# The RWKV scan of a two-block transformer on TensorE: products cut into column tiles of 64, products with a zero state and unused turns left out, one clearing, a scaling moved to ScalarE

## Chip, cores and metric

One core of a Trainium2 chip. The metric is the device time of one launch in microseconds (us). The kernel before took 2490.39 us, the median of three runs (2482.72 to 2494.51). All arithmetic named here is in float32.

## What is computed

The reference runs two transformer blocks over 256 context and 256 latent tokens: feed-forward layers, a first mixer, a second block with an RWKV-7 mixer beside latent attention, then experts, grouped attention and experts again. The change touches the RWKV scan alone. Cut to it:

```python
def wkv7_scan(state0, r, w, k, v, a_vec, b_vec, reverse):
    def step(S, inp):
        r_t, w_t, k_t, v_t, a_t, b_t = inp
        sa = jnp.einsum('bhij,bhj->bhi', S, a_t)
        S = (S * w_t[:, :, None, :] + sa[..., None] * b_t[:, :, None, :]
             + v_t[..., None] * k_t[:, :, None, :])
        return S, jnp.einsum('bhij,bhj->bhi', S, r_t)
...
    zero = jnp.zeros((B, RW_HEADS, RW_HEAD_DIM, RW_HEAD_DIM), jnp.float32)
    y_c, states_c = rwkv_scans(r_c, v_c, dirs_c, (zero, zero))
    y_l, _ = rwkv_scans(r_l, v_l, dirs_l, states_c)
```

There are 8 heads of width 64 and two directions, forwards and backwards. The scan over the context starts from a zero state, and the state after the latent tokens is not used.

## The kernel before, in words

The scan is class `Rwkv` (L2449). It works in blocks of 128 tokens. A **unit** is one block, one pair of heads `j` (two heads of 64 fill the 128 partitions) and one direction `d`; there are 4 blocks (`step` 0 to 3), 4 pairs and 2 directions, so 32 units, in the order of `todo` (L2502): all eight units of step 0, then step 1, and so on. Unit n continues the state of unit n - 8.

What a unit does, with the names of the tiles in brackets:

- ScalarE (ACT, `unit_act` L2921) takes exponentials of the summed log decays (`EI`, `EB`), helped by three columns in `sm`. VectorE (DVE, `unit_dve` L2968) multiplies them into the queries (`RA`) and the keys (`KB`, two halves q = 0, 1, which lie in the same memory as `XX`).
- **mm** (`mm_pe` L2898): for each half q the scores of both heads, `KB[b, q]` against `RA[b]`, 64 rows and 256 moving columns each. DVE masks them into `MM` with copy_predicated (`masks` L2979). GpSimd (POOL, `unit_pool` L3050) has cleared that `MM` beforehand (L3056); ACT copies two of its 64x64 blocks to `MC`.
- **levels** i = 0 to 6: a triangular matrix is inverted by doubling. A level is a product t, an ACT copy of it to `T1`, a product xx, and a DVE addition x into `XX`. POOL prepares the masked matrix `ML` of each level (two SBUF inputs, L3065). These products are on blocks of 64 rows and 64 columns; except in the last level the two blocks on the diagonal of the array are used.
- **kbt**: two TensorE transposes of the keys, copied to `KBt` by ACT.
- **wu0** (`wu0_pe` L2909): the state product and `MM` against the values `v`; **wu1**: the inverse `XF` against that; **y**: the state product and, in `out`'s right half, the keys against the values; **st**: the rest of the state's update; **uv**: four products of 128 rows and 64 columns that finish the output. DVE scales the state ahead of use (`ts`, L2998), and after **st** adds two 64x64 blocks to it and scales it again (`end`).

The order on every engine is written out by hand. `run` (L2693) starts a unit every 5 rounds, each round has four slots, and a unit's generator says `to(round, slot)` ahead of each piece, so that four or five units are under way, oldest first within a slot. `NS` = 4 sets of buffers take turns: unit n uses set n mod 4, so even sets always have direction 0 and odd ones direction 1. PSUM banks go round seven in turn; the eighth holds `out`.

In every 5 rounds TensorE (PE) meets, in this order: small level products; kbt; wu0 of an older unit; small products; mm for q = 0; y; wu1; small products; mm for q = 1; small products; st; uv. A row such as `ps<-rwRA,rwXX` names the moving tile first and the stationary one second; `64*128` are the rows and columns of the array that are used, and a float32 product leaves two instructions, so a row of x4 is two products. Set 0 lies in the tile `rwa`, others in `rwXX`, `rwRA` and so on; `rwWU` also holds `MC` and `ML`, `rwT` and `nv` hold `T1` and `EI`.

Of the kernel before, what the change touches and what calls it, by code (L numbers as in the profile page):

```python
# [2448 lines left out]
class Rwkv:  # L2449
# [18 lines left out]
    def late(self, st):  # L2468
# [7 lines left out]
        with ExitStack() as s1:  # L2476
# [8 lines left out]
                    T1=[P, 2, 64], sm=[P, 3])  # L2485
# [15 lines left out]
        self.IC = self.A[:, at + 384:at + 448]  # L2501
        self.todo = [(step, d, j) for step in range(4) for j in range(4) for d in range(2)]  # L2502
# [109 lines left out]
    def act(self, e):  # L2612
# [20 lines left out]
        S.meet(e, a, "prep")  # L2633
        self.run(e, self.unit_act, self.close_act)
# [174 lines left out]
    def unit_pe(self, e, n, step, d, j, B):  # L2809
# [11 lines left out]
        for i, li in self.levels():  # L2821
            r = 4 + 2 * i if i else 5
            if i == 6:
                yield from to(r, 0)
                self.wu0_pe(e, n, RA, MM, state, v)
# [17 lines left out]
            if i == 0:  # L2843
# [4 lines left out]
                for q in range(2):  # L2848
                    ins = e.transpose(ps[:, q * P:(q + 1) * P], KB[:, q, :], g.C("ident"))
# [34 lines left out]
        for hh in range(2):  # L2884
            ins = e.matmul(ps[:, hh * 64:(hh + 1) * 64], XF[:, hh, :], WU[:, 0, hh * 64:(hh + 1) * 64], True, True)
# [4 lines left out]
        if step < 3:  # L2890
            e.matmul(out[:, P:2 * P], KBt[:, 0, :], u, False, True).then_inc(*p.up(("st", n)))
# [17 lines left out]
    def wu0_pe(self, e, n, RA, MM, state, v):  # L2909
# [4 lines left out]
        e.wait_ge(*S.dve.at(("ts", n)))  # L2914
        e.wait_ge(*S.dve.at(("mk", n, 1)))
        e.matmul(ps[:, 0:P], RA[:, 0:P], state, True, False)
        for hh in range(2):
            ins = e.matmul(ps[:, hh * 64:(hh + 1) * 64], MM[:, hh, 256:384], v[:, hh * 64:(hh + 1) * 64], False, hh == 1)
        ins.then_inc(*p.up(("wu0", n)))

    def unit_act(self, e, n, step, d, j, B):  # L2921
# [4 lines left out]
        EB, EI, KBt, T1, WU, sm = (B[k] for k in ("EB", "EI", "KBt", "T1", "WU", "sm"))  # L2926
# [24 lines left out]
        e.activation(KBt[:, :, :], two(g.banks.of(("kbt", n))[:, 0:256]), ACT.Copy).then_inc(*a.up(("kbt", n)))  # L2951
        g.banks.done(("kbt", n), a.now())
# [15 lines left out]
    def unit_dve(self, e, n, step, d, j, B):  # L2968
# [4 lines left out]
        EB, EI, RA, KB, MM, ML, XX, XF, sm = (B[k] for k in ("EB", "EI", "RA", "KB", "MM", "ML", "XX", "XF", "sm"))  # L2973
# [23 lines left out]
        yield from to(3, 2)  # L2997
        e.tensor_scalar(state, state, sm[:, 1:2], None, MUL).then_inc(*v.up(("ts", n)))  # L2998
# [5 lines left out]
        e.wait_ge(*S.pe.at(("kbt", n)))  # L3004
# [22 lines left out]
        if step < 3:  # L3027
# [22 lines left out]
    def unit_pool(self, e, n, step, d, j, B):  # L3050
        g, o, S = self.g, self.S.pool, self.S
        MM, MC, ML = B["MM"], B["MC"], B["ML"]
# [1253 lines left out]
```

## Time and profile before

| | us |
|---|---|
| runs, median (lowest to highest) | 2490.39 (2482.72 to 2494.51) |
| the profiled execution, its own time | 2495.53 |
| its span in the trace | 2493.8 |
| PE busy in it | 2294.9 (92%) |
| DVE / ACT / POOL busy | 1775.2 / 1051.8 / 339.1 |
| mean granted clock of TensorE | 0.966 |

The span is what the trace covers of the profiled execution; some 2 us lie around it. Busy shares are averages over many stages; the scan lies at about 1352 to 1703 us of the span. The views used below are the busy times by stretch (`windows`), the timeline of one engine (start, duration of a group of instructions, the engine, line, operation and tiles, and in square brackets the engine's idle time before the group and what released it), and the instructions on one tile.

### The profile page before, as it was taken

The page shows a single profiled execution, that of the slowest core. Times are in us where ns is not written, and L with a number is a line of the kernel's source. Part 1 is how long each engine was busy: PE and PEld are TensorE (multiplying, and loading weights), DVE is VectorE, ACT ScalarE, POOL GpSimd, SP SyncE. Part 2 cuts the span into 40 slices and gives each one's busy share as a digit, 9 for nine tenths or more (in the row PEclk, how much of TensorE's full clock was granted, in tenths as well). Part 3 has the DMA queues.
Part 4 walks back from the last instruction along what each step waited for, and adds up shares of the span by engine and source line. Part 5 has one row for each costly group of instructions (what it writes and reads, how often), then busy time and mean ns, then how long its engine had stood idle before and what let it go on. Part 6 is the DMA issues. An engine that isn't in the chain of part 4 may idle for free.

```text
span 2493.8 us, 38600 instructions
## 1 busy us (share of the span) xinstructions
PE 2294.9 (92%) x14854; PEld 1690.2 (68%) x14854; DVE 1775.2 (71%) x3451; ACT 1051.8 (42%) x2069; POOL 339.1 (14%) x534
## 2 busy tenths in 40 slices
PE   7999998899999799899999999999899998998997
PEld 3778876645887699744454677774677775667775
DVE  5986887587837888725757777774788875748995
ACT  4222222234231444422234344442577763446884
POOL 0111110100000111000201333330121210001220
PEclk9999999999999999999998999999899999999998
DMA  8565652432226488411011000001389982126995
GB/s 333 205 235 205 227 201 102 166 111 92 92 85 219 168 286 284 158 59 68 34 43 43 2 3 3 3 2 43 129 313 342 327 292 98 51 85 215 338 340 196
DMA packets 114919, 386.46 MB, mean 155 GB/s; under 512 B 20144, under 2 KB 22320, under 8 KB 114480
## 3 DMA queue, kind: packets, MB, share of 16 engines
q1 hardware_dynamic: 76496, 275.81, 31.2%
q0 software_dynamic: 34848, 95.47, 11.2%
q10 hardware_dynamic: 3392, 12.72, 1.3%
q8 instruction: 118, 1.93, 0.3%
q14 instruction: 65, 0.53, 0.1%
HBM read 389.16 MB, written 26.21 MB: 167 GB/s over the span
## 4 chain that ended last, share of the span: by engine, by line
PE 37%; DVE 12%; DMA 9%; ACT 5%; issue 3%; POOL 1%; DVEq 0%; ACTq 0%; SPq 0%; POOLq 0%
PE ps L144 35%; DMA RG<-in_w 7%; DVE moe0wl L156 2%; PE ps L147 2%; DVE moe1wl L156 2%; DMA AR<-in_a 1%; DVE f2wl L156 1%; ACT moe0wh L153 1%; DVE acc L164 1%; ACT moe1wh L153 1%; DVE H L164 1%; ACT f2wh L153 1%; DMA moe0back<-moe_outs 0%; DVE X L164 0%; POOL rwWU L156 0%
## 5 line engine op out<-in xcount | busy, mean ns | idle before, releaser
L144 PE MATMUL ps<-H,RG 128*128 128x256 f32 (+2 forms) x1088 | 357.8, 490 | 14.0 <-ACT H L153 14.0
L164 DVE SCALAR_TENSOR_TENSOR acc<-AR,cs,acc 128x512 f32<-128x512 f32 x420 | 295.5, 748 | 43.0 <-DMA AR<-in_a 39.7
L144 PEld LDWEIGHTS ps<-H,RG 128*128 128x128 f32 (+1 forms) x1088 | 205.5, 193 | 150.0 <-issue 132.8
L156 DVE TENSOR_TENSOR moe0wl<-RG,moe0wh 128x1024 fp32r<-128x1024 f32 x144 | 173.8, 1222 | 44.9 <-ACT moe0wh L153 38.3
L153 ACT ACTIVATE moe0wh<-RG 128x1024 fp32r<-128x1024 f32 x144 | 151.0, 1060 | 77.2 <-DMA RG<-in_w 45.8
L203 POOL DMA_DIRECT2D AR<-in_a x152 | 81.1, 534 | 670.0 <-DVE acc L164 580.3
L156 DVE TENSOR_TENSOR moe1wl<-RG,moe1wh 128x1024 fp32r<-128x1024 f32 x120 | 144.6, 1222 | 22.3 <-ACT moe1wh L153 18.9
L153 ACT ACTIVATE moe1wh<-RG 128x1024 fp32r<-128x1024 f32 x120 | 126.0, 1060 | 45.7 <-DMA RG<-in_w 27.5
L144 PE MATMUL ps<-f1hh,f1wh 128*128 128x512 f32 x352 | 140.2, 398 | 4.8 <-DVE f1hl L156 4.8
L144 PE MATMUL ps<-f1hh,f1wl 128*128 128x512 f32 x352 | 137.9, 392 | 0.0
L144 PE MATMUL ps<-f1hl,f1wh 128*128 128x512 f32 x352 | 137.9, 392 | 0.0
L153 ACT ACTIVATE f1wh<-RG 128x1024 fp32r<-128x1024 f32 x66 | 69.5, 1059 | 150.8 <-PE ps L144 150.8
L144 PE MATMUL ps<-f2hh,f2wh 128*128 128x256 f32 x352 | 102.9, 292 | 13.4 <-DVE f2wl L156 8.3
L144 PE MATMUL ps<-f2hl,f2wh 128*128 128x256 f32 x352 | 100.9, 287 | 0.0
L144 PE MATMUL ps<-f2hh,f2wl 128*128 128x256 f32 x352 | 100.7, 286 | 0.0
L156 DVE TENSOR_TENSOR f1wl<-RG,f1wh 128x1024 fp32r<-128x1024 f32 x66 | 80.4, 1221 | 22.4 <-ACT f1wh L153 19.7
L144 PE MATMUL ps<-moe0wh,moe0xh 128*128 128x512 f32 x184 | 79.0, 429 | 9.6 <-DVE moe0wl L156 9.4
L156 DVE TENSOR_TENSOR f2wl<-RG,f2wh 128x1024 fp32r<-128x1024 f32 x66 | 80.4, 1221 | 9.8 <-ACT f2wh L153 9.5
L156 DVE TENSOR_TENSOR rwXX<-rwXX,ps 128x256 f32<-128x256 f32 (+1 forms) x120 | 47.3, 394 | 52.5 <-PE ps L144 51.7
L153 ACT ACTIVATE f2wh<-RG 128x1024 fp32r<-128x1024 f32 x66 | 68.2, 1053 | 38.9 <-PE ps L144 38.9
L144 PE MATMUL ps<-rwa 64*64 64x64 f32 (+3 forms) x1228 | 77.2, 241 | 7.5 <-POOL rwa L156 4.4
L144 PEld LDWEIGHTS ps<-f1hh,f1wh 128*128 128x128 f32 x352 | 66.5, 189 | 24.3 <-DVE f1hl L156 6.1
(637 smaller groups left out, 5688.7 us busy)
## 6 DMA issues: line engine op xcount, KB each, us to landing
RG<-in_w SPq DMA_DIRECT2D x524, 512.0 KB, 4.9
AR<-in_a POOLq DMA_DIRECT2D x152, 512.0 KB, 4.0
moe0back<-moe_outs ACTq DMA_DIRECT2D x4, 1024.0 KB, 9.0
CT<-in_consts ACTq DMA_DIRECT2D x1, 2546.0 KB, 14.1
X<-in_x ACTq DMA_DIRECT2D x1, 2048.0 KB, 12.0
moe_rows<-moe0ht POOLq DMA_DIRECT2D x4, 512.0 KB, 5.3
moe1back<-moe_outs ACTq DMA_DIRECT2D x2, 1024.0 KB, 5.8
X<-in_ctx ACTq DMA_DIRECT2D x1, 1024.0 KB, 5.5
```

Of the source, the lines that this page charges most:

```text
L144: return Silent() if self.e is None else self.e.matmul(out, lhs, rhs, start=start, stop=stop, skip_group_check=True)
L147: return Silent() if self.e is None else self.e.transpose(out, x, ident)
L153: return Silent() if self.e is None else self.e.activation(out, x, f, **k)
L156: return Silent() if self.e is None else self.e.tensor_tensor(out, a, b, op)
L164: return Silent() if self.e is None else self.e.scalar_tensor_tensor(out=out, in0=a, scalar=s, in1=b, op0=op0, op1=op1)
L203: return Silent() if self.e is None else self.e.dma_start(out, src)
```

## The change

Column tiles: mm, wu0, wu1, the state products, the keys' turns and the state update are each written as two products with 64 stationary columns, `both` = columns 0 to 63 and 64 to 127. The keys' turns become ordinary products with the identity instead of transposes, and are left out in step 3, whose state nobody uses. In step 0 the products with the zero state, and the scaling of that state, are left out. The state update yields only the two diagonal 64x64 blocks. POOL clears `MM` of all four sets once before the scan, no longer in each unit. The small columns `sm` of all units are made before the scan by six ACT instructions; ACT, not DVE, does the scaling `ts`, at another slot.

```diff
@@ act(), ahead of the scan
+        for d in range(2):
+            at = 63 if d == 0 else 64
+            mc = self.CU[d].rearrange("p j (c n) -> p j c n", n=P)[:, :, :, at]
+            e.activation(self.sm[:, d, 0, :, :], mc, ACT.Copy, scale=self.DECAY).then_inc(*a.up())
+            e.activation(self.sm[:, d, 2, :, :], mc, ACT.Copy, scale=-self.DECAY).then_inc(*a.up())
+            e.activation(self.sm[:, d, 1, :, :], mc, ACT.Exp, scale=-self.DECAY).then_inc(*a.up("sm"))
@@ pool(), ahead of the scan
+        for B in self.sets:
+            e.memset(B["MM"][:, :, :], 0.0).then_inc(*o.up("zeros"))
@@ unit_pe
-            if i == 0:
+            if i == 0 and step == 3:
+                yield from to(r, 2)
+            elif i == 0:
...
                 for q in range(2):
-                    ins = e.transpose(ps[:, q * P:(q + 1) * P], KB[:, q, :], g.C("ident"))
+                    for b in both:
+                        ins = e.matmul(ps[b, q * P:(q + 1) * P], KB[:, q, b], g.C("ident"), True, True)
...
-        e.wait_ge(*S.dve.at(("ts", n)))
-        e.matmul(out[:, 0:P], state, RA[:, P:2 * P], True, False)
+        if step:
+            e.wait_ge(*S.act.at(("ts", n)))
+            for b in both:
+                e.matmul(out[b, 0:P], state[:, b], RA[:, P:2 * P], True, False)
         if step < 3:
             e.wait_ge(*S.act.at(("kbt", n)))
-            e.matmul(out[:, P:2 * P], KBt[:, 1, :], v, False, False)
+            for b in both:
+                e.matmul(out[b, P:P + 64], KBt[:, 1, b], v[:, b], step == 0, False)
...
         for hh in range(2):
-            ins = e.matmul(ps[:, hh * 64:(hh + 1) * 64], XF[:, hh, :], WU[:, 0, hh * 64:(hh + 1) * 64], True, True)
+            for b in both:
+                ins = e.matmul(ps[b, hh * 64:(hh + 1) * 64], XF[:, hh, b], WU[:, 0, hh * 64:(hh + 1) * 64], True, True)
...
         if step < 3:
-            e.matmul(out[:, P:2 * P], KBt[:, 0, :], u, False, True).then_inc(*p.up(("st", n)))
+            for b in both:
+                ins = e.matmul(out[b, P:P + 64], KBt[:, 0, b], u[:, b], False, True)
+            ins.then_inc(*p.up(("st", n)))
@@ mm_pe
-        for hh, b in enumerate((slice(0, 64), slice(64, 128))):
-            e.matmul(got[hh][:, 0:256], KB[b, q, :], RA[b, :], True, True).then_inc(*p.up(("mm", n, q, hh)))
+        both = (slice(0, 64), slice(64, 128))
+        for c in both:
+            for hh, b in enumerate(both):
+                ins = e.matmul(got[hh][c, 0:256], KB[b, q, c], RA[b, :], True, True)
+                if c is both[1]:
+                    ins.then_inc(*p.up(("mm", n, q, hh)))
@@ wu0_pe
-        e.matmul(ps[:, 0:P], RA[:, 0:P], state, True, False)
+        if step:
+            e.wait_ge(*S.act.at(("ts", n)))
+            for b in both:
+                e.matmul(ps[b, 0:P], RA[:, b], state, True, False)
         for hh in range(2):
-            ins = e.matmul(ps[:, hh * 64:(hh + 1) * 64], MM[:, hh, 256:384], v[:, hh * 64:(hh + 1) * 64], False, hh == 1)
+            for b in both:
+                ins = e.matmul(ps[b, hh * 64:(hh + 1) * 64], MM[:, hh, 256 + b.start:256 + b.stop], v[:, both[hh]], not step, True)
@@ unit_act
-        e.activation(sm[:, 0:1], mc, ACT.Copy, scale=self.DECAY).then_inc(*a.up())
-        e.activation(sm[:, 2:3], mc, ACT.Copy, scale=-self.DECAY).then_inc(*a.up())
-        e.activation(sm[:, 1:2], mc, ACT.Exp, scale=-self.DECAY).then_inc(*a.up())
-        e.wait_ge(*a.now())
+        e.wait_ge(*a.at("sm"))
...
+        yield from to(4, 2)
+        if step:
+            e.wait_ge(*S.dve.at(("end", n - 8)))
+            e.activation(state, state, ACT.Copy, scale=sm[:, 1:2]).then_inc(*a.up(("ts", n)))
@@ unit_dve
-                e.wait_ge(*S.pool.at(("mz", n)))
+                e.wait_ge(*S.pool.at("zeros"))
...
-        yield from to(3, 2)
-        e.tensor_scalar(state, state, sm[:, 1:2], None, MUL).then_inc(*v.up(("ts", n)))
...
-            e.wait_ge(*S.pe.at(("kbt", n)))
+            if step < 3:
+                e.wait_ge(*S.pe.at(("kbt", n)))
@@ unit_pool
-        yield from to(1, 1)
-        if n >= self.NS:
-            e.wait_ge(*S.pe.at(("y", n - self.NS)))
-        e.memset(MM[:, :, :], 0.0).then_inc(*o.up(("mz", n)))
```

## Rows read from the trace of the kernel before

**Rows 1.** Timeline of PE: mm (q = 0) of units 14 and 31.

```profile
1504.57 0.70 PE L144 MATMUL ps<-rwRA,rwXX 64*128 64x256 f32 x4
...
1669.91 0.70 PE L144 MATMUL ps<-rwRA,rwXX 64*128 64x256 f32 x4 [0.36 <-DVE rwXX L156]
```

**Rows 2.** Stretches: length; busy PE, PEld, DVE, ACT, POOL (instructions); clock, DMA share, GB/s.

```profile
1400.00:1670.00 270.00, 255.94 (x4759) 209.99 (x4757) 197.69 (x637) 118.87 (x478) 98.11 (x196) 1.00 0.01 3
...
1499.06:1504.40 5.34, 4.90 (x104) 4.22 (x106) 5.02 (x17) 2.65 (x12) 1.86 (x4) 1.00 0.01 3
1504.40:1508.68 4.28, 4.28 (x74) 3.35 (x70) 2.21 (x8) 1.50 (x7) 1.63 (x4) 1.00 0.02 4
```

**Rows 3.** Timeline of PE, the first part of that period.

```profile
1501.02 0.44 PE L147 MATMUL ps<-CT,rwXX 128*128 128x128 f32 x2
1501.30 0.39 PE L144 MATMUL ps<-rwst,rwRA 128*128 128x128 f32 x2
1501.52 0.56 PE L144 MATMUL ps<-rwvk,rwMM 128*128 128x64 f32 x4
1502.01 0.27 PE L144 MATMUL ps<-rwXX,rwMM 64*64 64x64 f32 x1
...
1503.14 0.27 PE L144 MATMUL ps<-rwXX,rwWU 64*64 64x64 f32 x2 [0.44 <-POOL rwWU L156]
...
1503.55 0.45 PE L144 MATMUL ps<-rwa 64*64 64x64 f32 x8
```

**Rows 4.** Timeline of PE, the second part of that period, and st.

```profile
1505.20 0.49 PE L144 MATMUL ps<-rwRA,rwst 128*128 128x128 f32 x2
...
1505.75 0.56 PE L144 MATMUL ps<-rwWU,rwXF 128*128 128x64 f32 x4
1506.23 0.68 PE L144 MATMUL ps<-rwa 64*64 64x64 f32 x16
...
1507.08 0.70 PE L144 MATMUL ps<-rwRA,rwXX 64*128 64x256 f32 x4
1507.71 0.45 PE L144 MATMUL ps<-rwa 64*64 64x64 f32 x8
1507.99 0.40 PE L144 MATMUL ps<-rwXX,rwT 64*64 64x64 f32 x8
1508.23 0.40 PE L144 MATMUL ps<-rwT,rwXX 64*64 64x64 f32 x8
1508.56 0.49 PE L144 MATMUL ps<-rwWU,rwKBt 128*128 128x128 f32 x2
1508.98 0.44 PE L144 MATMUL ps<-rwMM,rwWU 128*64 128x128 f32 x4
```

**Rows 5.** Timeline of DVE, the same period: RA, the first key half, one addition.

```profile
1503.09 0.46 DVE L164 SCALAR_TENSOR_TENSOR rwRA<-rwkk,rwEB 128x128 f32<-128x128 f32 x1
...
1504.11 0.29 DVE L156 TENSOR_TENSOR rwXX<-rwbb,rwT 128x128 f32<-128x128 f32 x1
...
1506.96 0.42 DVE L156 TENSOR_TENSOR rwa<-rwa,ps 128x256 f32<-128x256 f32 x1 [0.89 <-PE ps L144]
```

**Rows 6.** Timeline of POOL, the same period.

```profile
1502.95 0.45 POOL L156 TENSOR_TENSOR rwa<-rwa 128x128 f32<-128x128 f32 x1
1503.35 0.95 POOL L182 MEMSET rwMM<- 128x1024 f32 x1
...
1504.68 0.45 POOL L156 TENSOR_TENSOR rwa<-rwa 128x128 f32<-128x128 f32 x1
```

**Rows 7.** Instructions on the state's tile, the scaling ts (durations in ns: least, median, most).

```profile
L161 DVE TENSOR_SCALAR rwst<-rwst,rwsm x21: 470/474/479, 1401.5 to 1662.2; 128x128 f32<-128x128 f32 x21
```

**Rows 8.** Timeline of ACT: the three small columns of one unit.

```profile
1508.51 0.39 ACT L153 ACTIVATE rwsm<-H 128x1 f32<-128x1 f32 x3
```

**Rows 9.** Start of the scan: POOL's first clearing, DVE's first masks.

```profile
1355.86 0.95 POOL L182 MEMSET rwa<- 128x1024 f32 x1
...
1364.88 0.77 DVE L176 COPY_PREDICATED rwa<-CT,ps 128x256 f32<-128x256 uint32 x2
```

More of the change, by code:

```diff
@@ L2484, in late @@
         size = dict(EB=[P, 129], RA=[P, 256], KBt=[P, 2, P], MM=[P, 2, 512], WU=[P, 2, P], XF=[P, 2, P], XX=[P, 2, 2, 64],
-                    T1=[P, 2, 64], sm=[P, 3])
+                    T1=[P, 2, 64])
         self.sets, at = [{}], 0
@@ L2501, in late @@
         self.IC = self.A[:, at + 384:at + 448]
+        self.sm = g.sb(st, "rwsm", [P, 2, 3, 4, 4])
         self.todo = [(step, d, j) for step in range(4) for j in range(4) for d in range(2)]
@@ L2824, in unit_pe @@
                 yield from to(r, 0)
-                self.wu0_pe(e, n, RA, MM, state, v)
+                self.wu0_pe(e, n, step, RA, MM, state, v)
             yield from to(r, 1)
@@ L2905, in mm_pe, with wu0_pe @@
         e.wait_ge(*S.dve.at(("kb", n, q)))
-        for hh, b in enumerate((slice(0, 64), slice(64, 128))):
-            e.matmul(got[hh][:, 0:256], KB[b, q, :], RA[b, :], True, True).then_inc(*p.up(("mm", n, q, hh)))
-    def wu0_pe(self, e, n, RA, MM, state, v):
+        both = (slice(0, 64), slice(64, 128))
[4 more added lines that the diff above has]
+                    ins.then_inc(*p.up(("mm", n, q, hh)))
+    def wu0_pe(self, e, n, step, RA, MM, state, v):
         g, p, S = self.g, self.S.pe, self.S
@@ L2913, in wu0_pe @@
             e.wait_ge(*tok)
-        e.wait_ge(*S.dve.at(("ts", n)))
         e.wait_ge(*S.dve.at(("mk", n, 1)))
-        e.matmul(ps[:, 0:P], RA[:, 0:P], state, True, False)
+        both = (slice(0, 64), slice(64, 128))
+        if step:
+            e.wait_ge(*S.act.at(("ts", n)))
+            for b in both:
+                e.matmul(ps[b, 0:P], RA[:, b], state, True, False)
         for hh in range(2):
-            ins = e.matmul(ps[:, hh * 64:(hh + 1) * 64], MM[:, hh, 256:384], v[:, hh * 64:(hh + 1) * 64], False, hh == 1)
+            for b in both:
+                ins = e.matmul(ps[b, hh * 64:(hh + 1) * 64], MM[:, hh, 256 + b.start:256 + b.stop], v[:, both[hh]], not step, True)
         ins.then_inc(*p.up(("wu0", n)))
@@ L2925, in unit_act @@
         mc = cu[:, 63:64] if d == 0 else cu[:, 64:65]
-        EB, EI, KBt, T1, WU, sm = (B[k] for k in ("EB", "EI", "KBt", "T1", "WU", "sm"))
+        EB, EI, KBt, T1, WU = (B[k] for k in ("EB", "EI", "KBt", "T1", "WU"))
+        sm = self.sm[:, d, :, j, ch]
+        state = self.ST[:, d, j, :]
         src, dst = self.halves(d)
@@ L2948, in unit_act @@
             e.activation(B["MC"][b, :, :], B["MM"][b, :, b], ACT.Copy).then_inc(*a.up(("mc", n)))
+        yield from to(4, 2)
+        if step:
+            e.wait_ge(*S.dve.at(("end", n - 8)))
+            e.activation(state, state, ACT.Copy, scale=sm[:, 1:2]).then_inc(*a.up(("ts", n)))
         yield from to(5, 2)
-        e.wait_ge(*S.pe.at(("kbt", n)))
-        e.activation(KBt[:, :, :], two(g.banks.of(("kbt", n))[:, 0:256]), ACT.Copy).then_inc(*a.up(("kbt", n)))
-        g.banks.done(("kbt", n), a.now())
+        if step < 3:
+            e.wait_ge(*S.pe.at(("kbt", n)))
+            e.activation(KBt[:, :, :], two(g.banks.of(("kbt", n))[:, 0:256]), ACT.Copy).then_inc(*a.up(("kbt", n)))
+            g.banks.done(("kbt", n), a.now())
         for i, li in self.levels()[1:]:
@@ L2972, in unit_dve @@
         mc = cu[:, 63:64] if d == 0 else cu[:, 64:65]
-        EB, EI, RA, KB, MM, ML, XX, XF, sm = (B[k] for k in ("EB", "EI", "RA", "KB", "MM", "ML", "XX", "XF", "sm"))
+        EB, EI, RA, KB, MM, ML, XX, XF = (B[k] for k in ("EB", "EI", "RA", "KB", "MM", "ML", "XX", "XF"))
         src, dst = self.halves(d)
@@ L3003, in unit_dve @@
         e.wait_ge(*S.pool.at(("ml", n, 0)))
-        e.wait_ge(*S.pe.at(("kbt", n)))
+        if step < 3:
+            e.wait_ge(*S.pe.at(("kbt", n)))
         e.tensor_tensor(XX[:, 1, :, :], ML[:, :, :], one, ADD).then_inc(*v.up())
@@ L3030, in unit_dve @@
             e.wait_ge(*S.pe.at(("y", n)))
-            e.wait_ge(*v.at(("ts", n)))
+            if step:
+                e.wait_ge(*S.act.at(("ts", n)))
             for lo in (0, 64):
                 q = slice(lo, lo + 64)
-                e.tensor_tensor(state[q, q], state[q, q], g.banks.of(("y", n))[q, P + lo:P + lo + 64], ADD).then_inc(*v.up())
+                e.tensor_tensor(state[q, q], state[q, q], g.banks.of(("y", n))[q, P:P + 64], ADD).then_inc(*v.up())
             e.wait_ge(*v.now())
@@ L3051, in unit_pool @@
         g, o, S = self.g, self.S.pool, self.S
[L3052 removed]
+        MC, ML = B["MC"], B["ML"]
         to = self.clock()
[L3054 to L3057 removed]
         for i, li in self.levels()[:-1]:
```

1 line of the change is left out of this document (removed).

## The prediction, written before the changed kernel ran

> **What bounds the kernel now.** I read the timeline of TensorE first, to find the beat of the scan. The first score product of unit 14 starts at 1504.57 us, that of unit 31 at 1669.91 [rows 1]: 165.34 us for 17 units, 9.73 each. The 32 units start one after another; without the first three and the one at the end there are 28 such periods, and 0.1 us in each is 2.8 us of the kernel. Next the busy times by stretch: from 1400 to 1670 us PE is busy 255.94 of 270, at the full clock (granted 1.00, the 2.4 GHz level) [rows 2]. That looks bound by PE, but the two parts of one period say more. From 1504.40 to 1508.68 PE has no idle moment and DVE works 2.21 of 4.28 us. From 1499.06 to 1504.40 it is the other way round: DVE works 5.02 of 5.34 us, its 17 instructions one behind the other (mask, state update, level additions, RA, first key half), and PE has idle time [rows 2]. Its one long gap there, 0.44 us, is ended by a POOL product [rows 3], which by the code waits for DVE's addition of the level before. So the period, 9.62 us here, is two chains end to end: a **DVE half** of about 5.4 us, from the last small product of a unit's level 2 to the first key half, and a **PE half** of about 4.2 us, from mm (q = 0) back to level 2. Only what leaves the PE half shortens the period.
>
> **Prices on PE.** Eight small instructions take 0.24 us (1507.99 to 1508.23), four on each of two tiles: 0.06 us each on its tile. From 1508.23 to 1508.56 a group of eight takes 0.33: where the shape changes, 0.09 us pass before the next weight load [rows 4]; between groups of one shape there is no such gap. Two instructions of 128 moving columns take 0.22 us (1501.30 to 1501.52) [rows 3], 0.11 each. Four of 128 rows and 64 moving columns take 0.49 us until the next shape [rows 3], as if they moved 128: I read that as the load of 128 stationary columns. Do column tiles run side by side? Four instructions on two tiles of 64 columns span 0.44 us, less than the 0.49 of two on the full array [rows 4], and the small ones of the levels overlap on two tiles as well. I take full overlap; no row shows four 64x64 tiles at once, and the other end, one after another, is the slower rival below.
>
> **The PE half, part by part** (start to start, in [rows 1, 4]).
> - mm, q = 0: 0.09 of gap and 0.63 (load 0.11, twice 256 columns at 0.21, gap 0.09). Afterwards it has the shape of its neighbours: 0.43 and one gap, 0.52. Saved 0.20.
> - y: 0.55 (load 0.11, state 0.22, keys 0.22). Afterwards 0.06 + 0.22 + 0.11 = 0.39. Saved 0.16, and another 0.22 for the eight units of step 0, without the state product.
> - wu1: 0.48; afterwards four per tile at 0.06 and a gap, 0.33. Saved 0.15.
> - mm, q = 1: gap 0.09, 0.63, and a load of 0.04 (1507.71 to 1507.99 instead of 0.24); afterwards 0.43. Saved 0.33.
>
> Together 0.84. What is late next: level 4's product starts at 1506.23 and DVE's addition to it ends at 1507.38 [rows 4, 5], 0.68 after the product's 0.47 us; only t of level 2 and mm (q = 1) lie between, then 0.67 long, and with the signal some 0.05 us are waited for. That leaves 0.79.
>
> **The DVE half.** kbt turns from 0.28 us into two pairs of products, 0.43 and a load of 0.06, as an estimate; wu0's 0.71 (1501.30 to 1502.01) becomes 0.22 + 0.23 + 0.09 [rows 3]; st, 0.42, becomes 0.17 and shares its shape with uv, whose load goes too, some 0.31 less [rows 4]. Sum on PE: about 0.27 less. I cost it at nothing: DVE's 5.02 us cover it, and PE's gap of 0.44 grows. Without that cover the 0.27 would count. Leaving out kbt in step 3 and wu0's state product in step 0 lies under the same cover.
>
> **DVE, ACT, POOL.** The scaling ts (0.47 us [rows 7]) leaves DVE in the PE half, where DVE idles 2.07 us [rows 2]: nothing. On ACT it replaces three columns of 0.39 us together [rows 8]; one instruction costs between a third and twice that, and ACT is busy about 4.2 of 9.6 us in the period [rows 2]: nothing. It waits for the state of eight units earlier, some 77 us ago, so nothing queues behind it; its reader wu0 comes twelve rounds later. The clearing (0.95 us [rows 6]) leaves POOL, busy 3.5 of 9.6. But two products queue behind it, and they now come earlier. The second of them ran from 1504.68 [rows 6], after the first key half (1504.11 for 0.29 us, beside the clearing and not slowed by it). Beside a POOL product RA took 0.46 us and ended at 1503.55, 0.15 after the product [rows 5, 6]. The level product that the second POOL product waits for ends at 1504.00 [rows 3], so POOL would start it at about 1504.1 and could hold the key half until 1504.7 (0.45 + 0.15 later): between nothing and 0.28 us at the end of the DVE half. I take the middle, 0.15, as the two start within 0.02 us of each other. So 0.64 a period, and 0.86 in step 0.
>
> The Trainium skill bears on just this: SBUF — State Buffer, Who interferes with whom, says that a DVE instruction with two SBUF inputs contends with a GpSimd instruction that reads SBUF, not with one that only writes, and that whichever issues first blocks the other wholly. By that rule the removed clearing harmed nobody and the products that move up do; if they win each time, the sum below would be 18 us. The key half and RA in the trace (0.29 against 0.46 us) agree with it.
>
> **Ends.** Ahead of the scan ACT makes six small instructions, by [rows 8] 0.8 us, and POOL clears four sets, 3.8 us from 1355.86 instead of 0.95; DVE's first masks come at 1364.88 [rows 9], so 5 us of cover are left: nothing. Units 0 to 2 and the three periods after 1669.91 change in parts only: 0 to 5 us, I take 2.
>
> **Sum.** 20 periods at 0.64 and 8 with a step 0 output at 0.86: 12.8 + 6.9 + 2 = 22 us. The profiled execution took 2495.5 us, so 2473.5 of its kind; it lies 5.1 over the median of the runs, 2490.4, and against that I predict 2468 us.
>
> **Rivals.**
> - *POOL always wins*: the key half loses 0.28, so 0.51 a period and 0.73 in step 0: 10.2 + 5.8 + 2 = 18 us, 2472. For: RA's 0.46. Against: the start times nearly tie. Chance 0.20.
> - *PE bounds everywhere*: the 0.27 of the DVE half count too and the key half isn't hit: 1.06 a period, 1.28 in step 0, 33 us, 2457. For: 95% busy over the scan. Against: 5.02 of 5.34 us on DVE. Chance 0.09.
> - *The PE half gets a chain of its own*: xx of level 4, DVE's addition, t of level 5, and masks that return the PSUM banks. The first has no slack left, the banks about 1 us. If 0.4 a period is waited there, 0.24 stays: 7 us, 2483. Against: DVE's 2.1 us of idle time in that half. Chance 0.14.
> - *Slower: column tiles on the same rows don't overlap*. mm takes 0.86 a half (q = 0: 0.23 more, q = 1: 0.09), y 0.71 (0.16 more), wu1 0.06 more: 0.54 in the PE half; kbt 0.92 and wu0 about 1.0 add 0.9 to the DVE half, less 0.2 of st and 0.44 of PE's gap: 0.26. 0.8 a period, 22 us, 2512. It decides below about 40% of overlap (0.54 of 1.38). Against: the four instructions in 0.44 us. With a TensorE clock that falls to its lower level in the longer gaps as the other way to get there (1.00 in both halves now), chance 0.06.
>
> **How the numbers follow.** The forecast has 0.51. The range 2455 to 2484 takes in the first three rivals and leaves out the slower one and the tails. 0.5%, about what a measurement of this kernel can tell from no change, is 12.5 us: forecast, POOL and PE everywhere are faster, 0.80; the chain in the PE half is the same, 0.14; slower 0.06.
>
> **What would show it.** Right: score products of 64x64 that follow small ones without a gap, some 0.43 us long; a period of 8.9 to 9.1 us, shorter while step 0's outputs are made; PE's gap ahead of level 1's product grown from 0.44 to about 0.7, still ended by POOL; no longer DVE in the first part. Wrong: a period near 9.6 with new gaps in the PE half, score products of 0.86, or a PE without its gap. The key half tells POOL's share: 0.29 us long or 0.45 and more.

## The result, and the profile after

The changed kernel took 2454.14 us (median of six runs, 2449.69 to 2464.47); the kernel before, in the same comparison, 2485.04 (six runs, 2475.51 to 2494.51). The ratio is 0.9871 with a 95% interval of 0.9836 to 0.9906: 31 us less, between 23 and 41. The forecast was 2468 in 2455 to 2484, so the time lies 0.9 us below the range: faster, as forecast, and by more.

The scan itself can be timed more sharply than the whole. mm (q = 0) of unit 3 starts at 1399.02 us and that of unit 31 at 1646.34, 247.3 us apart; in the kernel before it was 271.2. This "unit 3 to 31" is the measure of every run below. To see where it went, each period is cut at the two places that rows show directly: the start of mm (q = 0), and the start of level 2's addition on DVE. From mm to the addition is the PE half, from there to the next mm the DVE half. (The prediction's stretches part 0.17 us earlier, at the end of the first key half, and its sum gives the 0.09 of gap ahead of mm to the PE half.) The kernel before has 4.11 + 5.51 = 9.62 us in every period from unit 3 to unit 27. The busy times by stretch of the changed kernel, with the columns of [rows 2], show the whole and the two halves around unit 16's mm:

```profile
1400.00:1640.00 240.00, 219.97 (x5352) 179.60 (x5348) 181.58 (x595) 109.50 (x401) 73.25 (x164) 1.00 0.01 3
1506.48:1511.77 5.29, 4.69 (x120) 4.13 (x121) 4.94 (x17) 2.62 (x10) 1.67 (x5) 1.00 0.01 3
1511.77:1515.28 3.51, 3.51 (x90) 2.66 (x88) 1.73 (x5) 1.44 (x6) 1.02 (x3) 1.00 0.00 0
```

The clock stays at the full level. The PE half is 3.51 to 3.56 us now, 3.34 while step 0's outputs are made; the DVE half mostly 5.18 to 5.32. Periods are 8.5 to 8.6 us while step 0's outputs are made, then 8.7 to 8.85, and in 3 of the 25 from unit 3 to unit 28 9.17; the last four, in which step 3 has less to do, are 8.3 to 9.7, where the kernel before had 8.9 to 10.9. So both halves became shorter; the prediction had only the PE half shorter, and the DVE half a little longer.

The timeline of PE through that period answers to [rows 3, 4]: kbt, level 1's product, mm, y (two rows), wu1, the next small product, mm for q = 1, level 5's product, st.

```profile
1508.16 0.66 PE L144 MATMUL ps<-CT,rwXX 128*64 128x128 f32 x8
...
1510.49 0.27 PE L144 MATMUL ps<-rwXX,rwWU 64*64 64x64 f32 x2 [0.60 <-DVE rwXX L156]
...
1511.77 0.66 PE L144 MATMUL ps<-rwa 64*64 64x256 f32 x8
1512.36 0.44 PE L144 MATMUL ps<-rwRA,rwst 128*64 128x128 f32 x4
1512.63 0.28 PE L144 MATMUL ps<-rwvk,rwKBt 128*64 128x64 f32 x4
1512.74 0.40 PE L144 MATMUL ps<-rwWU,rwXF 128*64 128x64 f32 x8
1513.08 0.45 PE L144 MATMUL ps<-rwXX,rwT 64*64 64x64 f32 x8
...
1513.71 0.43 PE L144 MATMUL ps<-rwa 64*64 64x256 f32 x1
...
1514.33 0.45 PE L144 MATMUL ps<-rwXX,rwWU 64*64 64x64 f32 x8
...
1515.17 0.34 PE L144 MATMUL ps<-rwWU,rwKBt 128*64 128x64 f32 x4
```

The eight instructions of a 64x64 score product take 0.59 us to the next shape: four tiles at once do overlap. y takes 0.38 (0.55 before), wu1 0.34 (0.48). PE's gap ahead of level 1's product grew from 0.44 to 0.60.

The timelines of DVE and POOL in the same period answer to [rows 5, 6]. DVE: level 2's addition, masks, the state's update, then level 0's addition (1509.45), the output, level 3's addition, and the first key half; then the additions of level 4 and, a period later, level 2.

```profile
1506.48 0.42 DVE L156 TENSOR_TENSOR rwXX<-rwXX,ps 128x256 f32<-128x256 f32 x1 [1.05 <-PE ps L144]
1506.82 0.77 DVE L176 COPY_PREDICATED rwMM<-CT,ps 128x256 f32<-128x256 uint32 x2
1507.48 0.46 DVE L156 TENSOR_TENSOR rwst<-rwst,ps 64x64 f32<-64x64 f32 x2
...
1509.45 0.29 DVE L156 TENSOR_TENSOR rwXX<-ps,rwa 128x128 f32<-128x128 f32 x1
1509.78 0.29 DVE L156 TENSOR_TENSOR rwk<-rwk,ps 128x128 f32<-128x128 f32 x1
1509.98 0.42 DVE L156 TENSOR_TENSOR rwXX<-rwXX,ps 128x256 f32<-128x256 f32 x1
...
1511.42 0.29 DVE L156 TENSOR_TENSOR rwa<-rwbb,rwa 128x128 f32<-128x128 f32 x1
...
1513.81 0.42 DVE L156 TENSOR_TENSOR rwXX<-rwXX,ps 128x256 f32<-128x256 f32 x1 [0.47 <-PE ps L144]
...
1515.28 0.42 DVE L156 TENSOR_TENSOR rwXX<-rwXX,ps 128x256 f32<-128x256 f32 x1 [1.05 <-PE ps L144]
```

```profile
1509.89 0.46 POOL L156 TENSOR_TENSOR rwWU<-rwWU,nv 128x128 f32<-128x128 f32 x1 [3.31 <-DVE rwXX L156]
1510.30 0.41 POOL L156 TENSOR_TENSOR rwWU<-rwWU,rwa 128x128 f32<-128x128 f32 x1
...
1511.43 0.55 POOL L156 TENSOR_TENSOR rwWU<-rwWU,rwa 128x128 f32<-128x128 f32 x1
```

Read together they show the chain of the DVE half: level 2's addition, masks, state, level 0's addition (2.97 us after the start), POOL's product (3.41), whose end at 1510.35 lets PE start level 1's product 0.14 later (4.01), and two levels later mm (5.29). The gap of 0.60 is labelled with a DVE addition, but the product starts 0.14 us after the end of POOL's product here, and did so before (POOL's product below ends at 1503.00, level 1's product starts at 1503.14 [rows 3]): with several semaphores in one wait the view names the latest it finds, and the same distance in both kernels tells which one it is.

Now the same stations in the kernel before, first DVE, then PE and POOL:

```profile
1499.06 0.42 DVE L156 TENSOR_TENSOR rwa<-rwa,ps 128x256 f32<-128x256 f32 x1 [0.90 <-PE ps L144]
1499.39 0.77 DVE L176 COPY_PREDICATED rwMM<-CT,ps 128x256 f32<-128x256 uint32 x2
1500.13 0.47 DVE L156 TENSOR_TENSOR rwst<-rwst,ps 64x64 f32<-64x64 f32 x2
...
1502.11 0.29 DVE L156 TENSOR_TENSOR rwXX<-ps,rwa 128x128 f32<-128x128 f32 x1
1502.43 0.29 DVE L156 TENSOR_TENSOR rwk<-rwk,ps 128x128 f32<-128x128 f32 x1
1502.75 0.42 DVE L156 TENSOR_TENSOR rwa<-rwa,ps 128x256 f32<-128x256 f32 x1
```

```profile
1499.62 0.39 PE L144 MATMUL ps<-rwMM,rwvk 128*64 128x128 f32 x4
```

```profile
1502.54 0.46 POOL L156 TENSOR_TENSOR rwWU<-rwWU,nv 128x128 f32<-128x128 f32 x1 [3.63 <-PE ps L144]
```

The stations lie 3.05, 3.48, 4.08 and 5.51 us after level 2's addition. The first 0.08 of the difference arises between masks and state: 0.74 us from start to start before, 0.66 after. No idle time is shown in either, but uv, for which the state's update waits, ended at 1500.01 before and the update started 0.12 later. Neighbouring rows of DVE overlap: the masks' row ends 0.11 us after the update's start in the changed kernel and 0.03 before, so that a wait of 0.08 leaves no idle time to show. The same is seen between the output and level 3's addition, 0.32 us apart before and 0.20 after. So "17 instructions one behind the other" contained waits for PE. The other 0.14 arise between level 1's product and mm, 1.43 us before and 1.28 after (the gap of 0.09, and mm starting while the last small products still run).

### The profile page after: what moved, and what is told of

The parts are those of the page before. It is cut to its first block, busy times and chain, and to the rows that moved or that the text cites. A ratio compares the mean times of both kernels' runs of the same rounds, so it can differ in the third digit from the quotient of the medians.

```text
span 2462.6 us, 40033 instructions
## 1 busy us (share of the span) xinstructions
PE 2260.7 (92%) x15654; PEld 1656.0 (67%) x15654; DVE 1762.1 (72%) x3419; ACT 1044.9 (42%) x1995; POOL 316.8 (13%) x506
## 3 DMA queue, kind: packets, MB, share of 16 engines
q1 hardware_dynamic: 76496, 275.81, 31.5%
## 4 chain that ended last, share of the span: by engine, by line
PE 34%; DVE 14%; DMA 9%; ACT 4%; issue 3%; POOL 0%; DVEq 0%; ACTq 0%; SPq 0%; POOLq 0%
PE ps L144 33%; DMA RG<-in_w 7%; DVE moe0wl L156 2%; DVE moe1wl L156 2%; PE ps L147 2%; DMA AR<-in_a 1%; DVE rwXX L156 1%; DVE f2wl L156 1%; ACT moe0wh L153 1%; DVE acc L164 1%; ACT moe1wh L153 1%; DVE H L164 1%; DMA moe0back<-moe_outs 0%; DVE rwa L156 0%; ACT f2wh L153 0%
## 5 line engine op out<-in xcount | busy, mean ns | idle before, releaser
L144 PE MATMUL ps<-rwa 64*64 64x64 f32 (+1 forms) x1336 | 73.9, 243 | 8.4 <-DVE rwXX L156 2.9
L144 PEld LDWEIGHTS ps<-f2hh,f2wh 128*128 128x128 f32 x352 | 68.7, 195 | 18.1 <-issue 15.1
```

What stands on the lines that cost most here:

```text
L144: return Silent() if self.e is None else self.e.matmul(out, lhs, rhs, start=start, stop=stop, skip_group_check=True)
```

## The experiments

| run | time, us | ratio (interval) | unit 3 to 31, us | PE half, DVE half after step 0, us |
|---|---|---|---|---|
| before | 2485.04 | 1 | 271.2 | 4.10, 5.49 |
| changed | 2454.14 | 0.9871 (0.9836 to 0.9906) | 247.3 | 3.53, 5.21 |
| after_again | 2455.88 | 0.9891 (0.9865 to 0.9917) | 247.5 | 3.53, 5.21 |
| mm_only | 2476.39 | 0.9962 (0.9945 to 0.9979) | 260.5 | 3.84, 5.35 |
| mm_undone | 2469.88 | 0.9955 (0.9939 to 0.9971) | 258.6 | 3.78, 5.40 |
| masks_early | 2453.20 | 0.9880 (0.9856 to 0.9904) | 242.3 | 3.53, 5.04 |
| clear_back | 2454.38 | 0.9882 (0.9864 to 0.9900) | 246.5 | 3.54, 5.24 |
| ts_back | 2461.98 | 0.9905 (0.9887 to 0.9924) | 247.5 | 3.53, 5.22 |
| kbt_twice | 2469.68 | 0.9946 (0.9927 to 0.9966) | 252.9 | 3.53, 5.41 |
| masks_out | 2455.57 | 0.9891 (0.9874 to 0.9907) | 242.1 | 3.53, 5.04 |
| wu0_back | 2465.59 | 0.9910 (0.9890 to 0.9930) | 249.6 | 3.5, 5.2 to 5.6 |
| wu1_back | 2469.69 | 0.9928 (0.9911 to 0.9945) | 257.4 | 3.89, 5.21 |
| mm1_half | 2460.48 | 0.9897 (0.9876 to 0.9917) | 248.6 | 3.53, 5.2 |
| state_late | 2477.97 | 0.9963 (0.9950 to 0.9977) | 260.2 | 3.51, 5.8 to 5.9 |
| dve_half_only | 2484.96 | 0.9986 (0.9967 to 1.0005) | 272.3 | 4.11, 5.43 |
| before_again | 2480.55 | one run | 271.1 | 4.10, 5.50 |

The kernel before had medians of 2483.1, 2483.5, 2489.2 and 2488.5 us (20, 12, 14 and 17 runs) in the four comparisons. The halves are means over units 11 to 27; the occasional long periods (9.17 us in the changed kernel) are left out of most. Under each edit stands what was expected of it before it ran.

**after_again**, the changed kernel once more.

> The changed kernel once more, nothing edited. Theory A (the gain lies in the scan, in its PE half): from the first score product of unit 3 to that of unit 31 it takes 247 us again (271 before), the whole scan is some 26 us shorter, and what lies outside the scan differs from the kernel before by no more than 3 us either way, so 23 to 29 us under the kernel before. Rival B (the change also makes the stages after the scan faster, as the first profile with its 31 us shows): 29 to 33 us under it again, and the extra 5 us in the same places after the scan.

247.5 us again: the gain in the scan repeats to 0.2 us while the whole varies by 18.7 from run to run.

**mm_only**, the kernel before with the score products in column tiles, and **mm_undone**, the changed kernel without them.

```diff
-        for hh, b in enumerate((slice(0, 64), slice(64, 128))):
-            e.matmul(got[hh][:, 0:256], KB[b, q, :], RA[b, :], True, True)
+        for c in both:
+            for hh, b in enumerate(both):
+                e.matmul(got[hh][c, 0:256], KB[b, q, c], RA[b, :], True, True)
```

> The kernel before with one part of the change: the score products in four tiles of 64x64. Theory A: 0.20 and 0.33 us of the PE half go, less some 0.05 that DVE's addition of level 4 then keeps PE waiting, so a period of 9.1 to 9.15 instead of 9.62 and 13 to 15 us less than the kernel before. Rival (the gaps at a change of shape stay, or four tiles don't run side by side): a period above 9.4, under 6 us.

> The changed kernel with the score products back on 64 rows and 128 columns. Theory A: the period grows from 8.6 to 8.8 by 0.5 to 0.55, so 14 to 15 us more than the changed kernel, 10 to 14 less than the kernel before. Rival (most of the gain comes from wu0, wu1, y and st): under 6 us more than the changed kernel.

The scores alone give 10.7 us of the scan, 0.38 a period; taken out of the changed kernel they cost 11.1, 0.40. Some 0.25 of it lies in the PE half and the rest in the DVE half, at whose end mm starts earlier. The prediction had 0.48 for them (0.53 less the 0.05 waited). The other edits give the rest, 13 us.

**masks_early**, the second pair of masks ahead of level 2's addition, out of the DVE half.

```diff
-        yield from to(4, 2)
+        yield from to(4, 0)
         masks(1)
```

> The changed kernel with one thing moved on DVE alone: the masks of the second key half, two copy_predicated of 0.33 to 0.43 us, stand ahead of the addition of level 2 instead of behind it, where DVE idles for about 1 us. No work is added or removed on any engine. Theory A (DVE's chain bounds the first half of the period): the DVE half gets 0.35 to 0.65 us shorter and PE's gap of 0.6 us ahead of level 1's product shrinks by as much, 10 to 17 us less than the changed kernel. Rival B (PE bounds the whole period, its gap being only the other side of a full engine): within 3 us of the changed kernel.

5 us, for 0.66 us of DVE's work taken out of the half. The timeline of DVE says why so little: level 2's addition, the state's update, level 0's addition.

```profile
1501.28 0.42 DVE L156 TENSOR_TENSOR rwXX<-rwXX,ps 128x256 f32<-128x256 f32 x1
1502.07 0.47 DVE L156 TENSOR_TENSOR rwst<-rwst,ps 64x64 f32<-64x64 f32 x2 [0.36 <-PE ps L144]
...
1504.06 0.29 DVE L156 TENSOR_TENSOR rwa<-ps,rwa 128x128 f32<-128x128 f32 x1
```

The update now waits 0.36 us for PE. Level 0's addition comes 2.78 us after level 2's instead of 2.97, and the half is shorter by just that. The half is neither DVE's work nor PE's: it is a chain that goes back and forth. This kernel has a scan 5 us shorter than the changed one, but over the whole the two can't be told apart (2453.2 and 2455.9 us in one comparison).

**masks_out**, the same with the output's copy or addition moved from behind level 0's addition to a later slot.

```diff
-            yield from to(21, 0)
+            yield from to(22, 2)
```

> The changed kernel with the second pair of masks issued ahead of level 2's addition (as in the run masks_early, 242.3 us from unit 3 to 31) and the output's copy or addition moved from behind level 0's addition to DVE's idle time ahead of level 1's addition. Theory A (DVE's chain from level 2's addition to the first key half is the bound of that half, now shortened by 0.3 us more): 0.15 to 0.3 us a period less than masks_early, 234 to 238 us from unit 3 to 31, PE's gap ahead of level 1's product down from 0.41 to under 0.2. Rival B (PE's own work or the wait for the y products, 0.36 us ahead of the state's addition, is by now the bound): 242 us as in masks_early, and the freed 0.3 us turn up as idle time of DVE. Rival C: the y bank, which this copy frees, comes back later and the next unit's y products wait: 2 to 6 us slower than masks_early.

242.1 us: rival B, nothing gained for 0.3 us of DVE's work. The output stands behind level 0's addition, and the chain leaves DVE there.

**clear_back**, POOL's clearing in every unit again (its wait, its memset and the waits on it as in the kernel before).

> The changed kernel with POOL's clearing of MM put back into each unit (and not done once ahead of the scan). Theory A (the prediction's: the DVE half is DVE's own chain, and POOL's products that moved up can only hold the key half): with the clearing back, the key half is 0.29 us long again and the score product's start for unit 3 to 31 takes the 247.4 us of the changed kernel or up to 4 us less; total 0 to -4 us against it. Rival B (the clearing itself was on the path, since PE's long gap ahead of level 1's product was ended by POOL): the products come later, PE's gap grows, 0.1 to 0.3 us a period are lost, 3 to 8 us slower, and this is where the gain beyond the forecast came from.

0.8 to 0.9 us less from unit 3 to 31, 0.03 a period; the key half takes 0.29 us again where it took 0.58, and those three periods fall from 9.17 to about 8.9. Theory A, at the small end: the POOL products that moved up cost next to nothing.

**ts_back**, the scaling on DVE again, in the slot before `masks(1)`.

> The changed kernel with the scaling of the state back on DVE (0.47 us in each of the 24 units that have a state), between the score masks of the PE half. Theory A (DVE idles over 2 us in the PE half, the prediction costs the move at nothing): unit 3 to 31 takes 247.4 us, within 2 us. Rival B (the addition of level 4, for which PE already waits some 0.15 us, comes later by what of the 0.47 us stands in front of it): 0.2 to 0.4 us in each of 24 units, 5 to 10 us slower; the move to ACT would then be a part of the gain that the forecast left out.

The halves and 247.5 us stay: the move to ACT is worth nothing, as forecast. On the whole time the interval overlaps that of the changed kernel.

**kbt_twice**, the keys' turns issued twice.

```diff
-                for q in range(2):
+                for q in (0, 1, 0, 1):
```

> The changed kernel with the key transposes issued twice to the same PSUM region: four more products of 128 moving columns on two column tiles, about 0.43 us more of PE in the DVE half of 24 units. Theory A (DVE's chain covers PE there; PE's gap ahead of level 1's product is 0.56 to 0.60 us): the gap shrinks to some 0.15 us, unit 3 to 31 takes 247.4 to 250 us. Rival B (PE bounds both halves): 24 times 0.43, 10 us slower.

Neither: 5.5 us, 0.26 for each of the 21 periods from unit 3 on that hold a doubled kbt. First PE's doubled group, then DVE:

```profile
1502.87 1.09 PE L144 MATMUL ps<-CT,rwXX 128*64 128x128 f32 x16
```

```profile
1504.08 0.29 DVE L156 TENSOR_TENSOR rwXX<-rwWU,rwa 128x128 f32<-128x128 f32 x1 [0.27 <-PE ps L144]
```

The addition that overwrites the keys' memory waits for kbt, and stands ahead of level 0's addition. Of the 0.43 us more on PE 0.17 are covered, because DVE reaches that addition only then; the rest comes through. PE's gap of 0.60 behind it was no cover for work ahead of it. From unit 24 on, in step 3, where kbt is left out, the periods are those of the changed kernel. The whole time rose by more than the scan's 5.5 us; its runs spread from 2462 to 2479, and where the rest went was not followed up.

**wu0_back**, wu0 on the full array.

```diff
-            for b in both:
-                e.matmul(ps[b, 0:P], RA[:, b], state, True, False)
+            e.matmul(ps[:, 0:P], RA[:, 0:P], state, True, False)
...
-            for b in both:
-                ins = e.matmul(ps[b, ...], MM[:, hh, 256 + b.start:256 + b.stop], ...)
+            ins = e.matmul(ps[:, ...], MM[:, hh, 256:384], ...)
```

> The changed kernel with wu0's products on the full array again (two of 64 and one of 128 moving columns on 128x128 instead of column tiles; the zero state's product stays left out). wu0 lies in the DVE half, where the prediction costed 0.17 us less of PE work at nothing. In the changed kernel the DVE half (start of level 2's addition to the start of the next mm, q = 0) takes 5.21 us and the PE half 3.53 (3.34 while step 0's outputs are made). Theory A, from the runs so far (the DVE half is a chain of hand-overs, in which an addition of DVE waits for the products behind wu0): the DVE half becomes 5.30 to 5.40, the PE half stays, unit 3 to 31 takes 250 to 252.5 us. Rival (the prediction's: DVE's own instructions cover it): both halves and 247.4 us unchanged.

2.2 us, 0.08 a period: just short of theory A's range, but not by its way. Level 3's addition comes 0.3 us later, but it stands behind level 0's addition, and POOL's product still starts 3.41 us after level 2's. What is lost is lost in the key half: from unit 3 to 28 it takes 0.50 to 0.58 us in 10 periods, in the changed kernel in 3. It now comes just behind a POOL product. DVE and POOL ahead of unit 16's mm:

```profile
1509.22 0.51 DVE L156 TENSOR_TENSOR rwa<-rwbb,rwa 128x128 f32<-128x128 f32 x1
```

```profile
1509.16 0.41 POOL L156 TENSOR_TENSOR rwWU<-rwWU,rwa 128x128 f32<-128x128 f32 x1
```

**wu1_back**, wu1 on the full array.

```diff
-            for b in both:
-                ins = e.matmul(ps[b, ...], XF[:, hh, b], WU[:, 0, ...], True, True)
+            ins = e.matmul(ps[:, ...], XF[:, hh, :], WU[:, 0, ...], True, True)
```

> The changed kernel with wu1's products on the full array again. wu1 lies in the PE half, ahead of the level 4 product; the prediction priced it at 0.15 us a period. Theory A (it stands ahead of the chain level 4 product, addition, level 5 product, so no wait hides it): the PE half 3.68 instead of 3.53, the DVE half unchanged, unit 3 to 31 about 251.5 us. Rival (the PE half has slack at this place): 247.4 us.

The PE half grows by 0.36 us, not 0.15; 10 us in all. PE's timeline, the second row of y, wu1, the next:

```profile
1513.59 0.28 PE L144 MATMUL ps<-rwvk,rwKBt 128*64 128x64 f32 x4
1513.81 0.66 PE L144 MATMUL ps<-rwWU,rwXF 128*128 128x64 f32 x4
1514.40 0.45 PE L144 MATMUL ps<-rwXX,rwT 64*64 64x64 f32 x8
```

From start to start 0.22 and 0.59, against 0.11 and 0.34 in the changed kernel: alone among column tiles, wu1 brings a second change of shape with it, 0.11 us ahead of it, which it did not have between y and wu1 of the kernel before. It has no slack at this place.

**mm1_half**, the scores of q = 1 over 128 instead of 256 columns; the outputs lack what the other columns bring.

```diff
+                cols = 256 if q == 0 else 128
-                ins = e.matmul(got[hh][c, 0:256], KB[b, q, c], RA[b, :], True, True)
+                ins = e.matmul(got[hh][c, 0:cols], KB[b, q, c], RA[b, 0:cols], True, True)
```

> The changed kernel with the score products of q = 1 over 128 instead of 256 moving columns; it leaves out the products of those keys with the second half of RA, so that the outputs lack them. 0.21 us less of PE between the level 4 product and the level 5 product. Theory A (the level 5 product already waits some 0.15 us for DVE's addition of level 4): of the 0.21 us at most 0.06 come back, the PE half 3.47 to 3.53, unit 3 to 31 within 2 us of 247.4. Rival (PE's stream bounds this half, as the prediction had it with 0.05 of wait): the PE half 3.33 to 3.38, 4.5 to 6 us less.

Nothing: from unit 3 to 28 218.4 us in both kernels (the 1.2 us by which the table has it longer lie behind, where the clock fell, last section). First PE, the score product of q = 1 and level 5's product, then DVE's additions of levels 4 and 2:

```profile
1510.21 0.32 PE L144 MATMUL ps<-rwa 64*64 64x128 f32 x1
...
1510.32 0.39 PE L144 MATMUL ps<-rwa 64*64 64x128 f32 x6
1510.82 0.45 PE L144 MATMUL ps<-rwXX,rwWU 64*64 64x64 f32 x8
```

```profile
1510.30 0.42 DVE L156 TENSOR_TENSOR rwXX<-rwXX,ps 128x256 f32<-128x256 f32 x1 [0.47 <-PE ps L144]
...
1511.78 0.42 DVE L156 TENSOR_TENSOR rwXX<-rwXX,ps 128x256 f32<-128x256 f32 x1 [1.05 <-PE ps L144]
```

Level 5's product starts 0.61 us after the score product, in the changed kernel with twice the columns 0.62, and 0.52 after level 4's addition in both. From level 4's addition to level 2's it takes 1.48 us, in the changed kernel 1.47, a floor; in the kernel before 1.72. No column of this product is on the path any more.

**state_late**, masks_early with the state's update moved behind level 0's addition.

```diff
-        yield from to(20, 0)
+        yield from to(20, 2)
```

> The changed kernel with the second pair of masks ahead of level 2's addition (as in masks_early, 242.3 us from unit 3 to 31, DVE half 5.03) and the update of the state from its place ahead of level 5's addition to behind level 0's addition of the next unit. In masks_early DVE waits 0.36 us for the y products ahead of the state's update. Theory A (that wait is the bound of the DVE half there): level 0's addition and POOL's product behind it come 0.15 to 0.35 us earlier, the DVE half 4.75 to 4.95, unit 3 to 31 235 to 240 us. Rival B (the update's 0.8 us then stand in front of level 3's addition and RA, and the next wait, PE's for POOL's product, was as late): 242 us or more.

260.2 us, rival B and worse. Level 0's addition does not come earlier (2.77 us after level 2's), since the addition ahead of it waits 0.32 us for kbt, and the update's 0.8 us now delay level 3's addition, RA and the keys.

```profile
1509.52 0.29 DVE L156 TENSOR_TENSOR rwXX<-rwWU,rwa 128x128 f32<-128x128 f32 x1 [0.32 <-PE ps L144]
```

**dve_half_only**, the kernel before with kbt, wu0 and st in column tiles and nothing else.

> The kernel before with only kbt, wu0 and st in column tiles of 64; scores, y, wu1, the zero state's products, clearing and scaling as before. The prediction costed these three at nothing (0.27 us less of PE under the cover of DVE's 5.02 us). Theory A (DVE waits for PE at two places of the DVE half that the idle column doesn't show, some 0.07 us ahead of the state's update for st and uv, and 0.11 us ahead of level 3's addition for the products behind wu0): the DVE half falls from 5.50 us to 5.30 to 5.42, the PE half stays at 4.11, unit 3 to 31 takes 266 to 269 us instead of 271.2, the whole 2 to 5 us less than before. Rival (the prediction's cover): the halves and 271.2 us stay.

Between the two: the period falls from 9.62 to 9.54. DVE, then POOL:

```profile
1499.15 0.42 DVE L156 TENSOR_TENSOR rwXX<-rwXX,ps 128x256 f32<-128x256 f32 x1 [0.90 <-PE ps L144]
1499.49 0.77 DVE L176 COPY_PREDICATED rwMM<-CT,ps 128x256 f32<-128x256 uint32 x2
1500.15 0.46 DVE L156 TENSOR_TENSOR rwst<-rwst,ps 64x64 f32<-64x64 f32 x2
...
1502.12 0.29 DVE L156 TENSOR_TENSOR rwXX<-ps,rwa 128x128 f32<-128x128 f32 x1
...
1502.98 0.59 DVE L164 SCALAR_TENSOR_TENSOR rwRA<-rwkk,rwEB 128x128 f32<-128x128 f32 x1
```

```profile
1502.56 0.46 POOL L156 TENSOR_TENSOR rwWU<-rwWU,rwa 128x128 f32<-128x128 f32 x1 [3.56 <-PE ps L144]
1502.97 0.46 POOL L156 TENSOR_TENSOR rwWU<-rwWU,nv 128x128 f32<-128x128 f32 x1
```

The state's update starts 0.66 us after the masks, no longer 0.74, and level 0's addition 2.97 after level 2's, no longer 3.05: this 0.08 is what reaches the period. Level 3's addition comes 0.19 earlier, off the chain, and RA, 0.59 us long instead of 0.46, loses 0.13 of it beside a POOL product. From unit 3 to 28 it is 237.9 us against 239.9. The total of 272.3 in the table is spoiled at its end, where the clock fell (last section).

**before_again**, a second trace of the kernel before.

> The kernel before, unchanged, for a second trace. Theory: unit 3 to 31 takes 271.2 us within 0.3, and what lies ahead of unit 3 and behind unit 31's first score product differs from the first trace (1398.7 and 823.9 us) by up to 10 us in all, as it does between the traces of kernels that are the same there. Rival: the same 1398 and 824 us within 2, so that the change itself shortened what lies outside of the scan by some 5 us.

271.1 us from unit 3 to 31, and unit 3's mm at 1394.21 instead of 1398.73. The rest of the span is 2207.6 us, where the first trace had 2222.6; the two traces of the changed kernel have 2215.3 and 2205.7. What lies outside scatters by 15 us in one and the same kernel, and the ranges of the two overlap, so no run shows a gain there.

## Why the prediction was right and wrong

**The mechanism held in its main part.** Two halves in turn, PE's shorter through column tiles that overlap, the products left out worth 0.22 us more in step 0 (PE half 3.34 against 3.56). y and wu1 came out at 0.38 and 0.34 us, forecast 0.39 and 0.33; mm (q = 0) gave 0.15 ahead of it and 0.04 to the next row, forecast 0.20. ts is worth nothing, as forecast; the new work ahead of the scan delays nothing that shows (unit 0's mm at 1364.1 and 1361.1 us in the two traces of before, 1364.7 and 1359.0 in those of the changed kernel).

**The step that failed is the DVE half: a loss of 0.15 us to POOL, and nothing for kbt, wu0 and st.** The key half was to be held by the product that moved up. It usually is not: at 1511.42 it issues 0.01 us ahead of POOL's product and takes 0.29, while that takes 0.55. In a 9.17 us period of the changed kernel it is the other way round, DVE and then POOL:

```profile
1493.59 0.58 DVE L156 TENSOR_TENSOR rwXX<-rwbb,rwT 128x128 f32<-128x128 f32 x1
```

```profile
1493.56 0.46 POOL L156 TENSOR_TENSOR rwa<-rwa 128x128 f32<-128x128 f32 x1
```

Three such periods of 25, 0.38 longer each than the usual 8.79, make 0.05 us a period, and clear_back finds 0.03, not 0.15. The Trainium skill's rule (SBUF — State Buffer, Who interferes with whom), that the shared port is an exclusive lock and that the order of issue decides who is blocked, agrees with both rows in who loses. The loss is less than the whole overlap: the key half lost 0.29 us where 0.43 lay beside POOL's product, and POOL some 0.1 where 0.28 lay beside the key half. What was wrong in the forecast was the share of cases, taken as one half.

And "DVE's 5.02 us cover it" read busy time as a chain. The chain of this half crosses to PE twice ahead of level 0's addition (uv, kbt) and leaves DVE for POOL and PE behind it. st brought the state's update 0.08 forward (dve_half_only), which was costed at nothing. wu0, behind the chain's turn to POOL, counts only where it decides whether the key half or a POOL product issues first (wu0_back). For kbt the cover held, but only just: its 0.2 us more cost nothing in dve_half_only, and of another 0.43 us 0.26 came through (kbt_twice). So "only what leaves the PE half shortens the period" fell too; masks_early takes 0.19 a period out of the DVE half and leaves the PE half as it is.

Nor did the key half end this half in the kernel before. It ended 0.17 us ahead of mm there [rows 1, 5], and 0.40 in every second period, with PE's small products in between; in the changed kernel it ends 0.06 to 0.13 ahead. That room let mm's own saving through, 0.15 of it ahead of mm.

**mm (q = 1) was sized a little too large**: 0.33 less 0.05 of wait, against 1.72 - 1.47 = 0.25 to level 2's addition. The floor that the prediction named (level 4's addition) is there, and mm1_half shows that it is reached.

**The sum, by measured terms**: 0.19 for mm (q = 0), 0.17 for y, 0.14 for wu1, 0.25 for mm (q = 1) and 0.08 from st, less 0.05 to POOL, are 0.78 a period where 0.64 was forecast; measured 0.76 (162.9 to 149.9 us over the 17 periods from unit 11 to 28). In step 0 0.78 + 0.22, and without hits by POOL 0.05 more, 1.05; measured 1.07 against 0.86. With 2.4 us in the last three periods that is 23.9 us from unit 3 to unit 31, where the forecast had 19.7. For the ends it had 2 more, and the traces show about 1: from unit 0's mm to unit 3's 34.60 and 33.09 us before, 34.34 and 32.99 in the changed kernel; from unit 31's mm to its last uv row, in the one trace of each kernel whose clock stays at the full level there, 32.2 before and 31.5 in the changed kernel. So the scan explains some 3 us of the miss.

**The rest of the miss lies in the base and in scatter.** The prediction stood on the three runs it had, 2490.4; six runs have 2485.0, so 5.4 of the 13.9 us between forecast and result come from there. From 2485.0 the same saving gives 2462.7, and the same range around it would have held the result. The remaining 5 us or so are the part of the measured 31 that the scan does not show. The interval of that gain, 23 to 41, takes in the scan's 25. Over the changed kernel's two traces and the twelve edited kernels, the gain of the whole less the gain from unit 3 to 31 lies between -4.4 and 7.0 us, with a mean of 1.7, and the first result is the 7.0: as far as these runs tell, it was luck. That the change shortens anything outside of the scan was not shown.

**The rivals.** POOL always wins: fallen (clear_back). PE bounds everywhere: fallen, though its time, 2457, came nearest, by luck; mm1_half takes 0.21 us from PE and gains nothing, and PE still idles 0.60. A chain of its own in the PE half: it exists, but costs 0.08 to 0.1 of the saving, not 0.4. No overlap of column tiles: fallen.

## What to carry to other kernels

A half that is 94% busy on one engine is not covered by that engine: follow the chain by the distance from start to start of neighbouring rows, in which waits show that leave no idle time between overlapping rows, and cost an edit by whether it stands ahead of the place where the chain leaves for the next engine. A tile shape is priced by its neighbours: wu1 was worth 0.14 us where the shapes around it changed too, and 0.36 where it alone did not. Where three runs scatter by 12 us, a base taken from them is itself uncertain by more than many a term of the sum, and the range has to hold that.

## What was not expected of the hardware

TensorE's granted clock falls for some microseconds near the end of the scan in most traces, at another place in each. In dve_half_only it fell inside the last periods; the busy times by stretch:

```profile
1640.00:1649.00 9.00, 7.52 (x184) 6.45 (x180) 6.83 (x22) 4.42 (x18) 3.48 (x7) 0.98 0.01 3
1649.00:1656.00 7.00, 6.82 (x70) 5.04 (x68) 2.40 (x8) 1.57 (x8) 1.07 (x3) 0.53 0.00 0
```

For 7 us it was near the 1.2 GHz level, after a stretch in which PE worked 7.5 of 9 us; the last three periods took 34.4 us instead of 31.3. Of the 16 traces, 11 have 10 us with a mean clock below 0.97 somewhere between 1630 and 1710 us; the first trace of the kernel before is one of them (0.51 from 1700.90 to 1707.80), its second is not, nor is the first of the changed kernel. So a single trace can carry 1 to 3 us that belong to no edit.
